# Second norm's full tiles turned by DMA, odd-width transfers in two, first loads issued ahead of the branch

## The edit

In eight parts. (1) The second norm's tiles whose rows are a multiple of 16 (the 128-row ones) are turned by a transposing DMA from SyncE's queue straight into `hT`, and the gain is multiplied in place; the 120- and 102-row tiles are still turned on TensorE. (2) Transfers of 102 rows are made as 96 and 6 rows; those of 128 and 120 rows stay whole. (3) The first x tile, the constants, the second x tile and the two GpSimd operations of the identity come ahead of the branch, in both programs; the rest of the x tiles stays behind it. (4) The gate constants are computed after the first norm of the first block, and on even cores the late constants wait for the fourth x tile. (5) `act` is laid out by slab and block, part of it in `misc`; the arena is 288 bytes smaller and `u` starts at one address in both programs. (6) The weights lie in memory in each program's order of loading. (7) The odd program merges its streams in another way. (8) The scheduler picks banks by other rules: on even cores it keeps an aligned pair of banks free, on odd ones it prefers a bank whose partner is held.

```diff
+    def mark(self):
+        self.pre = [o.i for o in self.ops if o.eng in ("sp", "pool")]
+        for i in self.pre:
+            self.ops[i].prio = i - 1e6
...
-    def schedule(self, nbanks, window=48, hold=6.0):
+    def schedule(self, nbanks, strict, window=48, hold=6.0):
...
-                t = max(bank_free[k:k + n])
-                if best is None or t < best[0]:
-                    best = (t, k)
-            return best
+                if strict and not oldest:
+                    rest = [h or k <= j < k + n for j, h in enumerate(held)]
+                    if not any(not rest[j] and not rest[j + 1] for j in range(0, nbanks, 2)):
+                        continue
+                key = (not strict and n == 1 and not held[k ^ 1] and not oldest, max(bank_free[k:k + n]))
+                if best is None or key < best[0]:
+                    best = (key, k)
+            return None if best is None else (best[0][1], best[1])
...
     def run(E, e):
+        known = {}
+        odd.run(E, e, known, 0)
         pid = E.partition_id()
         with E.If(pid & 1):
-            odd.run(E, e)
+            odd.run(E, e, dict(known), 1)
         with E.Else():
-            even.run(E, e)
+            even.run(E, e, dict(known), 1)
...
+def row_cuts(w):
+    if max(k for k in range(1, 17) if w % k == 0) >= 12:
+        return [(0, w)]
+    m = w // 16 * 16
+    return [(0, m), (m, w)]
+
+
+def rows_start(E, out, in_):
+    made = [E.dma_start(out=out[a:z, :], in_=in_[a:z, :]) for a, z in row_cuts(out.shape[0])]
+    return made if len(made) > 1 else made[0]
...
-        UO = O_OG + 16384 if odd else O_MG
+        UO = 16 * max(TOK_EVEN, TOK_ODD)
...
+        act_off = {}
+        at = {"arena": 0, "misc": 0}
+        for j in range(22):
+            for b in range(NB):
+                sp = "arena" if at["arena"] + 2 * TB[b] <= ARENA else "misc"
+                act_off[j, b] = (sp, at[sp])
+                at[sp] += 2 * TB[b]
...
         load_more()
         P.dma("sp", lambda E: E.dma_start(out=cst[:], in_=cst_d), writes=[b_cst], chan=b_cst, nbytes=20000)
-        for _ in range(3):
-            load_more()
-
+        load_more()
         idf, b_idf = U[:].rearrange("p h d -> p (h d)")[:, 0:128], b_U
         P.op("pool", lambda E: E.memset(idf, 0.0), writes=[b_idf])
...
+        P.mark()
+        for _ in range(2):
+            load_more()
...
+        def dma_transp(xs, b_xs, gcol, dst, b_dst, t, w):
+            out = dst[:, :, t * w:(t + 1) * w]
+            P.dma("sp", lambda E: E.dma_start_transpose(out=out, in_=xs), reads=[b_xs], writes=b_dst, chan=cyc("dtr", ch_tr),
+                  nbytes=524288)
+            tt(out, out, cst[:, gcol:gcol + 8].rearrange("p (c o) -> p c o", o=1).to_broadcast([128, 8, w]), ALU.mult,
+               b_dst + [b_cst], b_dst)
...
-                        transp(xs_[0:CH, :], b_xs, G2, hTs[b], [b_hT[b][tm]], tm, CH)
+                        (dma_transp if CH % 16 == 0 else transp)(xs_[0:CH, :], b_xs, G2, hTs[b], [b_hT[b][tm]], tm, CH)
...
             drain(norm_gen(hTs[0], mn(0)))
+            gate_consts()
             load_next([xm[5], xm[6], xm[7], xm[7]], 4)
-            late_consts()
+            late_consts([xm[3]])
...
-            merge((seq(halo_gen(), conv_gen(0, P1S)), 26.0), (npre(3), 2.5))
-            merge((seq(pf_gen(3), pt_gen(2), pv_gen(3)), 16.2), (norm_gen(hTs[1], mn(1)), 2.5))
-            merge((conv_gen(1, P1S), 23.4), (npre(4), 2.5))
-            merge((seq(pf_gen(4), pt_gen(3), pv_gen(4)), 16.2), (norm_gen(hTs[2], mn(2)), 2.5))
-            merge((conv_gen(2, P1S), 23.4), (norm_gen(hTs[3], mn(3)), 2.5), (pt_gen(4), 2.5))
+            merge((seq(halo_gen(), conv_gen(0, P1S)), 26.0), (seq(npre(3), norm_gen(hTs[1], mn(1))), 5.0))
+            merge((conv_gen(1, P1S), 23.4), (seq(pf_gen(3), pt_gen(2), pv_gen(3)), 12.5), (seq(npre(4), norm_gen(hTs[2], mn(2))), 5.0))
+            merge((conv_gen(2, P1S), 23.4), (seq(pf_gen(4), pt_gen(3), pv_gen(4)), 12.5), (norm_gen(hTs[3], mn(3)), 2.5))
+            drain(pt_gen(4))
...
-        P.schedule(8)
+        P.schedule(8, not odd)
```

More of the change, by code:

```diff
@@ L34 @@
 KB = 1024
-ARENA = 88 * KB + 288
+ARENA = 88 * KB
 HT_BYTES = 16 * max(TOK_EVEN, TOK_ODD)
@@ L107 @@
     __slots__ = ("i", "eng", "fn", "deps", "dur", "chan", "nbytes", "aset", "vbs", "nsucc", "succ", "need", "ready",
-                 "fin", "pos", "extra", "prio")
+                 "fin", "pos", "extra", "prio", "nd")
 DMA_RATE = 310.0e3
@@ L122, in __init__ @@
         self.lead = 0
+        self.pre = []
         for e in ENGS:
@@ L137, in _add @@
         o.extra = []
+        o.nd = 1
         o.prio = o.i - self.lead
@@ L172, in op, with dma @@
         self._add(eng, fn, reads, writes, dur, aset, None, 0)
-    def dma(self, eng, fn, reads=(), writes=(), chan=None, nbytes=524288):
+    def dma(self, eng, fn, reads=(), writes=(), chan=None, nbytes=524288, nd=1):
         if chan.dsem is None:
@@ L178, in dma @@
         self._add(eng, fn, reads, writes, 0.6 if eng == "pool" else 0.1, None, chan.dsem, nbytes)
-    def schedule(self, nbanks, window=48, hold=6.0):
+        self.ops[-1].nd = nd
+    def mark(self):
[3 more added lines that the diff above has]
+    def schedule(self, nbanks, strict, window=48, hold=6.0):
         ops = self.ops
@@ L201, in schedule @@
         left = len(ops)
+        pre_left = {e: sum(1 for i in self.pre if ops[i].eng == e) for e in ENGS}
+        pre_set = set(self.pre)
         for o in ops:
@@ L226, in schedule @@
                 cand = sorted(avail[e], key=lambda i: ops[i].prio)[:window]
+                if e == "pe" and head_pe < len(pend_pe) and pend_pe[head_pe] in avail[e] and pend_pe[head_pe] not in cand:
+                    cand.append(pend_pe[head_pe])
+                if pre_left[e]:
+                    first = min(i for i in self.pre if ops[i].eng == e and ops[i].fin is None)
+                    cand = [i for i in cand if i == first]
                 rows = []
@@ L255, in schedule @@
             avail[e].remove(i)
+            if i in pre_set:
+                pre_left[e] -= 1
             for v in o.vbs:
@@ L302, in number @@
                 if o.chan is not None:
-                    cnt[o.chan] = cnt.get(o.chan, 0) + 16
+                    cnt[o.chan] = cnt.get(o.chan, 0) + 16 * o.nd
                     self.val[i] = (o.chan, cnt[o.chan])
@@ L307, in number, with run @@
                     self.val[i] = ("P_" + e, n)
-    def run(self, E, e):
+    def run(self, E, e, known, part):
         ops, val = self.ops, self.val
-        known = {}
         own = "P_" + e
-        for i in self.order[e]:
+        npre = sum(1 for i in self.pre if ops[i].eng == e)
+        for i in self.order[e][:npre] if part == 0 else self.order[e][npre:]:
             o = ops[i]
@@ L327, in run @@
             if o.chan is not None:
-                o.fn(E).then_inc(self.sems[o.chan], 16)
+                made = o.fn(E)
+                for z in made if o.nd > 1 else [made]:
+                    z.then_inc(self.sems[o.chan], 16)
             else:
                 o.fn(E).then_inc(self.sems[own], 1)
-        if e == "sp":
+        if e == "sp" and part == 1:
             for b in self.finals:
@@ L341, in emit_both @@
     even.number()
+    assert odd.pre == even.pre
+    for i in odd.pre:
+        assert odd.val[i] == even.val[i] and odd.ops[i].deps == even.ops[i].deps
     def run(E, e):
+        known = {}
+        odd.run(E, e, known, 0)
         pid = E.partition_id()
         with E.If(pid & 1):
-            odd.run(E, e)
+            odd.run(E, e, dict(known), 1)
         with E.Else():
-            even.run(E, e)
+            even.run(E, e, dict(known), 1)
     @block.tensor
@@ L663, in pair, with act_v @@
             return tokpair(i)[0][:, 0:2 * T], pair_b[i, T]
[L665 to L674, removed]
+        act_off = {}
[5 more added lines that the diff above has]
+                at[sp] += 2 * TB[b]
+        assert at["misc"] <= 6144
+        act_b = [[reg(f"act{j}_{b}", *act_off[j, b], 2 * TB[b]) for b in range(NB)] for j in range(22)]
+        def act_v(j, b):
+            sp, o_ = act_off[j, b]
+            return (arena if sp == "arena" else misc)[:, o_ // 2:o_ // 2 + TB[b]]
         c1s = []
@@ L703, in load_next @@
             slot_of[name] = s
-            idx = names.index(name)
+            idx = nxt["i"] - 1
             parts = SLABS[name]
@@ L746, in load_more @@
                 k = n % NX
-                P.dma("sp", lambda E: E.dma_start(out=xt1[k][0:w_, :], in_=x_d[row:row + w_, :]), reads=[xgate[n]] if n in xgate else [],
+                P.dma("sp", lambda E: rows_start(E, xt1[k][0:w_, :], x_d[row:row + w_, :]), reads=[xgate[n]] if n in xgate else [], nd=len(row_cuts(w_)),
                       writes=[b_xt1[k], xm[n]], chan=b_xt1[k])
@@ L770, in build_prog, with gate_consts @@
         P.op("dve", lambda E: E.tensor_copy(out=ident[:], in_=idf), reads=[b_idf], writes=[b_ident])
```

(67 more changed lines are left out.)

## The program it belongs to

```python
h = rmsnorm(x, norm_mix_g[l])
proj = h @ w_in[l]
q_raw, f_raw, i_raw, g_raw, c_gate, b_gate, xb, gate_a, gate_b = jnp.split(proj, offsets, axis=-1)
y_a = hgrn2_mixer(q_raw, f_raw, i_raw, g_raw, lb_all[l], hg_norm_g[l]) @ w_branch_a[l]
y_b = short_conv_mixer(c_gate, b_gate, xb, conv_w[l]) @ w_branch_b[l]
merged = jax.nn.sigmoid(gate_a) * y_a + jax.nn.sigmoid(gate_b) * y_b
x = x + merged @ w_out[l]                       # (B, L, 1024)
h2 = rmsnorm(x, norm_ffn_g[l])                  # the second norm
x = x + swiglu(h2, w_ffn_gate[l], w_ffn_up[l], w_ffn_down[l])
return rmsnorm(x, norm_final_g)
```

## Baseline

| what | value |
|---|---|
| time, median of 3 runs | 1013.63 us (1013.42 to 1047.32) |
| profiled execution: its time, span of its slowest core (core 4) | 1016.44 us, 1014.9 us |
| spans of the even cores 0, 2, 4, 6 | 1011.2, 1010.7, 1014.9, 1011.0 us |
| spans of the odd cores 1, 3, 5, 7 | 1011.2, 1012.0, 1009.9, 1009.5 us |
| core 4 busy: TensorE, VectorE, ScalarE | 974.9 us (96%), 435.5 us (43%), 376.3 us (37%) |
| load of an x1 tile, from issue to landing (median) | 4.4 us |

### Profiler output for the unedited kernel

How to read it: one execution, slowest core, us unless ns; L and a number is a source line. 1 busy time by engine, 2 the same in 40 slices (tenths; PEclk the granted TensorE clock), 3 DMA queues, 4 the chain that set the end, 5 groups by cost and what they waited for, 6 DMA issues and landing times.

```text
span 1014.9 us, 15424 instructions; the slowest of 8 cores (1009.5 to 1014.9 us)
## 1 busy us (share of the span) xinstructions
PE 974.9 (96%) x5574; PEld 526.6 (52%) x5574; DVE 435.5 (43%) x678; ACT 376.3 (37%) x668; POOL 24.6 (2%) x52
## 2 busy tenths in 40 slices
PE   0889999999999999999999999999999999999997
PEld 0435646455556554455555645555464655444455
DVE  3535467776877664566544212122221212223223
ACT  3434285948586742445534111111111111111112
POOL 2000000000000000000000000000000000000000
PEclk9999999999999999999999999999999999999999
DMA  6982405100003544334387040203003053323112
GB/s 125 237 199 46 79 1 94 33 1 2 1 1 55 113 97 112 116 119 140 124 176 150 1 84 1 43 1 64 21 5 79 2 125 125 125 106 119 63 63 59
DMA packets 18947, 78.74 MB, mean 78 GB/s; under 512 B 2224, under 2 KB 2224, under 8 KB 15792
## 3 DMA queue, kind: packets, MB, share of 16 engines
q0 software_dynamic: 6336, 33.03, 18.5%
q1 hardware_dynamic: 12393, 44.38, 13.2%
q10 hardware_dynamic: 135, 0.25, 0.1%
HBM read 93.05 MB, written 17.63 MB: 109 GB/s over the span
## 4 chain that ended last, share of the span: by engine, by line
PE 90%; DMA 4%; ACT 2%; issue 2%; DVE 1%; SPq 1%; POOL 0%; ACTq 0%; DVEq 0%; POOLq 0%
PE pf L830 60%; PE pf L1454 16%; PE pf L841 10%; DMA ring<-wall 3%; DMA ring<-xall 1%; ACT arena L806 1%; PE pf L859 1%; PE pf L1079 1%; SPq L747 0%; ACT L806 0%; PE pf L1254 0%; PE pf L1256 0%; PE pf L1215 0%; PE pf L1234 0%; PE pf L1304 0%
## 5 line engine op out<-in xcount | busy, mean ns | idle before, releaser
L830 PE MATMUL pf<-hT,ring 128*128 128x384 bf16 (+2 forms) x3200 | 607.8, 346 | 6.4 <-DMA ring<-wall 3.2
L830 PEld LDWEIGHTS pf<-hT,ring 128*128 128x128 bf16 x3200 | 311.9, 98 | 273.2 <-issue 11.3
L1454 PE MATMUL pf<-ring,arena 128*128 128x512 bf16 (+2 forms) x735 | 159.8, 373 | 0.0
L806 ACT ACTIVATE rtmp<-pf 128x512 f32<-128x512 f32 (+2 forms) x114 | 59.9, 531 | 203.2 <-PE pf L830 196.5
L1454 PEld LDWEIGHTS pf<-ring,arena 128*128 128x128 bf16 (+1 forms) x735 | 76.2, 105 | 78.1
L810 DVE TENSOR_TENSOR arena<-rtmp,pf 128x512 bf16<-128x512 f32 (+2 forms) x85 | 51.7, 609 | 143.1 <-PE pf L830 129.5
L806 ACT ACTIVATE arena<-pf 128x512 f32<-128x512 f32 (+11 forms) x145 | 77.7, 572 | 75.5 <-PE pf L830 68.8
L830 PE MATMUL pf<-arena,ring 128*128 128x512 bf16 (+2 forms) x320 | 70.8, 345 | 1.5 <-ACT arena L806 1.4
L806 ACT ACTIVATE rtmp<-hT 128x1024 bf16<-128x1024 f32 (+3 forms) x19 | 18.4, 967 | 130.7 <-DVE hT L810 130.7
L841 PE MATMUL pf<-ring,hT 128*128 128x512 bf16 (+1 forms) x272 | 62.6, 379 | 0.0
L806 ACT ACT_TABLE_LOAD x44 | 56.5, 1283 | 6.6 <-DVE sso L1262 3.7
(11 more groups left out here) (101 smaller groups left out, 572.9 us busy)
## 6 DMA issues: line engine op xcount, KB each, us to landing
ring<-wall POOLq DMA_DIRECT2D x24, 1024.0 KB, 11.4
ring<-xall SPq DMA_DIRECT2D x14, 512.0 KB, 8.7
arena<-xall SPq DMA_DIRECT2D x14, 512.0 KB, 4.4
x1spill<-arena SPq DMA_DIRECT2D x14, 512.0 KB, 3.0
hT<-x1spill SPq DMA_DIRECT2D x14, 512.0 KB, 4.4
out<-hT SPq DMA_DIRECT2D x14, 512.0 KB, 2.6
ring<-wall POOLq DMA_DIRECT2D x12, 256.0 KB, 10.6
ring<-wall POOLq DMA_DIRECT2D x6, 512.0 KB, 5.8
```

What stands on the lines that cost most here:

```text
L806: P.op("act", lambda E: E.activation(out=rs(out), in_=rs(in_), func=func, **kw), reads=reads, writes=writes, dur=dur, aset=ASET[func] if f ...
L830: last = E.matmul(pb(bk)[:, 0:ncol], lhsT=sl[:, o_:o_ + 128], rhs=rhs[:, c, :], start=(c == 0), stop=(c == kc - 1))
L1454: last = E.matmul(pb(bk)[0:CH, 0:w], lhsT=act_v(c)[:, r0:r0 + CH], rhs=rl[c], start=(c == 0), stop=(c == 21))
```

## Timing with the edit

The edit saved 0.8% of the run time.

The time went from 1013.63 to 1005.18 us (medians). The ratio is 0.992, with a 95% interval from 0.99 to 0.9939. The profiled execution's slowest core is now core 6 with 1003.3 us; the even cores' spans are 1001.7, 1001.8, 1000.1 and 1003.3 us, the odd cores' 998.1, 998.3, 994.8 and 995.7 us. The odd cores won more (13.1 to 15.1 us between the two profiled executions), but after the change an even core ended last in each of four executions. Before it, neither kind did so regularly: in 21 further executions of the kernel before, an odd core ended last in 12 and an even one in 8.

What follows compares the result with a forecast made beforehand. The prediction took TensorE on the even cores, the slowest, as the bound where the change acts. It subtracted 7.5 us for transposes and 4 us for the start from 1013.6 us, giving 1002 us, range 995 to 1011.

Steps and rivals of the forecast that it cites:

- 14 tiles at 0.54 us make 7.5 us: Second norm, even cores: 14 tiles of 128 rows leave TensorE's full stream for the DMA, saving 7.5 us.
- Loads ahead of the branch win 4 us: Start of the kernel: even cores issue x tiles 4.6 us earlier, ahead of the branch; taken as 4 us.
- The odd cores' parts do not matter, since the even cores end last: Odd cores: split 102-row transfers and new stream order shorten only cores that do not end last; nothing charged.
- No other term: Whole kernel: only the second norm's 7.5 us and the start's 4 us were subtracted from 1013.6 us.
- The way to the other side: Second norm: transposing transfers delay spill stores and x loads; TensorE waits 1.2 us for each of 14 tiles, ending at 1019 us.

## Review

### Why the prediction was right, and which terms were mis-sized

The main cause of the gain is what was predicted: 14 tiles of the second norm left TensorE's stream on the even cores (and 12 on the odd ones), in a stage where TensorE has no idle time. TensorE's last stretch here means the time from the last matmul of the step that adds the intra-chunk term, near 350 us, to the last one of the down projection, near 1000 us. With the transposes put back and all else of the change kept, the kernel took 1011.03 us, and the last stretch on the even cores grew by 6.1 us; with the transposes moved to the DMA and nothing else changed, the kernel took 1007.33 us, and the same stretch shrank by 6.1 us. The forecast was 1002 us, 1.1% faster; the kernel came to 1005.18 us, 0.8% faster. Of 8.45 us, 6.1 are this. That the forecast came so close has some luck in it: both of its terms were too large, and a part of the change that it put at nothing won 1.6 us.

- *14 tiles at 0.54 us make 7.5 us.* The mechanism held, the size did not: 6.1 us, or 0.44 us a tile. The 0.54 us came from TensorE's busy time, and that counts the end of each row of transposes (a single one is recorded with 219 ns), which the next matmul overlaps. The chain of core 6 of the kernel before shows what a tile takes of the stream (start, duration, what):

```profile
411.19 0.89 PE pf L859 x16
412.09 0.05 issue
412.14 2.54 PE pf L830 x11
```

  16 transposes, two tiles, take 0.89 us before the next matmul starts, 0.445 us a tile; 14 x 0.445 = 6.2 us. That is 0.89 / 16 = 56 ns from start to start, at a granted clock of 1.00, its upper level (2.4 GHz). The Trainium skill, in "TensorE: Matmul & The Clock Gate", section "Wait — 56ns, not 53.3ns?", gives 55.6 ns for a 128-column matmul back to back at that level; the trace agrees.

- *Loads ahead of the branch win 4 us.* This step was too large. The first x tile did leave 4 to 6 us earlier on the even cores, but with the loads put back behind the branch the kernel took 1007.06 us, so they are worth about 2 us. The prediction took the time of the first issue for the time of the start, and it read that issue from the core that was latest (7.17 us; 5.03 to 6.07 us on the other even cores). The norm of the first block needs four tiles, and the third still left behind the branch, at 9.0 us. Moving the third and fourth ahead too did not help (1006.21 us): GpSimd's first weight load behind the branch then came at 11.4 to 12.7 us, not at 8.3 to 9.3 us, though that this is the whole reason is not shown. And from 30 to 60 us the DMA engines are as busy as before (0.97 against 1.00); on the slowest core TensorE's matmuls at 55.17 us still waited for a weight transfer of 16.77 us.

- *The odd cores' parts do not matter, since the even cores end last.* This premise did not hold. In the profile from which it was read, core 4 ended last because it had begun late: the first matmul of the intra-chunk step came at 157.1 us there and at 151.6 to 153.3 us on the other even cores. In 21 further executions of the kernel before, the slowest odd core ended last in 12. So the odd cores had to gain as much as the even ones. The transposes that left them did a part of it: their spans went from 1010.0 us in the mean to 1002.2 us with the transposes moved and nothing else, and to 996.2 us with the whole change. With only the transposes and the bank rule of the next point, the odd cores ended last in three of four runs, at up to 1006.7 us. Which of the odd cores' own parts (the new merge, the split transfers, their bank rule) did the rest was not tried.

- *No other term.* One was left out. The rule that keeps a pair of PSUM banks free on the even cores shortens TensorE's stream by 1.6 us: from the first matmul of the intra-chunk step to the last one of the down projection it took 845.0 us without the rule and 843.4 us with it, and the kernel without it took 1008.9 us. The rule changes the order of the work: the middle stretch, from the first to the last matmul of the intra-chunk step, is shorter with it (196.7 against 200.9 us), and the last one is longer (646.6 against 644.1 us). A part of the 1.6 us is seen in TensorE's waits on core 2 from 200 to 410 us (waiting line and what it waited for: us in all, times, longest). Before:

```profile
PE pf L830 <- ACT arena L806: 3.2, 4, 1.4
PE pf L927 <- DVE Gd L810: 0.5, 1, 0.5
PE pf L1254 <- DVE misc L1219: 0.4, 1, 0.4
```

  After:

```profile
PE pf L877 <- ACT arena L853: 3.3, 3, 1.3
```

  That is 4.1 us of waits before and 3.3 us after, on core 6 as on core 2. The other half of the 1.6 us is not placed.

- *The way to the other side* was that the transposing transfers would hold up the spill stores and x loads behind them, until TensorE ran dry. Its price, 1.2 us of waiting a tile, was set without a row to read it from. It did not happen: they landed in 3.2 us in the median, and TensorE was busy for 144.98 of the 145 us from 410 to 555 us.

In the measured gain 6.1 us (transposes) and 1.6 us (bank rule) are shown on every even core. What is left of 8.45 us, 0.75 us by the medians, goes to the start and to a clock that no longer falls. It is no more than the spread of the kernel before, which took 1012.33 to 1013.78 us in 21 further executions, and how it is shared out is not settled.

Nor is it settled why the early loads' 2 us do not show on top. The kernel with all but these loads gained 5.9 us (1007.06 against 1012.97 us for the kernel before in the same series), less than the 7.7 us of transposes and bank rule; so other parts of the change seem to put the start back by about as much as the loads win. Which ones is open: the bank rule, added to the transposes alone, put the first matmul of the intra-chunk step about 2.5 us later, but taken out of the whole change it did not bring it forward (152.7 against 151.6 us in the mean), in one execution each.

### What to carry to other kernels

Price work that leaves a full engine by the chain of waits, from the start of that work to the start of what follows it, and not by its busy time: here 0.445 against 0.54 us a tile. A load issued some 5 us earlier wins those 5 us only if no other load, branch or full queue stands before the first use; count what the first use needs, and look at which of those comes last. When the slowest cores gain, look at how far behind the others are, for they cap it; and look at more than one execution, since here another kind of core ended last in most of them.

### What the runs showed of the hardware that was not expected

Reading the core's number ahead of the branch took longer while x tiles were under way. GpSimd reads it in two steps; these are the second steps on core 0 (duration in ns three times, start in us), with nothing, two x tiles and four x tiles issued ahead:

```profile
L372 POOLq TENSOR_LOAD <-partition_id x1: 490/490/490, 2.0 to 2.0; - x1
```

```profile
L372 POOLq TENSOR_LOAD <-partition_id x1: 2098/2098/2098, 2.9 to 2.9; - x1
```

```profile
L372 POOLq TENSOR_LOAD <-partition_id x1: 2540/2540/2540, 3.7 to 3.7; - x1
```

So GpSimd has the number at about 2.5, 5.0 and 6.2 us, and its first weight load came at 6.38, 8.47 and 12.60 us. With nothing ahead it was past the branch by 3.08 us, where it clears a buffer; with tiles ahead this work stands in front of the branch, and the weight load is the first operation behind it. On SyncE the first step of the read took 2.83 us with two tiles ahead, against 0.85 us in the kernel before. What fills the time from the read to the weight load the profile does not show.

The granted clock fell on some cores and not on others after the same waits. Windows of core 0 from 320 to 350 us before, with the change, and with the change but the old bank rule (columns as in the windows above):

```profile
320.00:350.00 30.00, 27.30 (x183) 17.18 (x182) 18.88 (x34) 22.88 (x38) 1.58 (x3) 0.94 0.57 107
```

```profile
320.00:350.00 30.00, 28.72 (x210) 19.00 (x208) 23.52 (x43) 20.78 (x36) 1.62 (x3) 1.00 0.57 107
```

```profile
320.00:350.00 30.00, 27.31 (x170) 17.05 (x169) 17.09 (x31) 23.85 (x37) 1.58 (x3) 0.94 0.70 132
```

Before, cores 0 and 2 have a mean of 0.94 there, a mix of 2.4 and 1.2 GHz, and cores 4 and 6 have 1.00, with the same kinds of waits of TensorE in it (on core 2 they are 0.52, 0.47 and 1.43 us, on core 6 0.51, 0.47 and 1.43 us). From the first to the last matmul of the intra-chunk step it took 202.6 and 202.3 us on the first two and 200.9 us on the others, so a fall costs about 1.5 us. With the shorter waits of the changed kernel no even core fell in the profiled execution.

A transposing transfer is not as cheap by the byte as a plain one. It moves 128 x 1024 x 2 bytes, 256 KB, in 3.2 us to landing, where a spill store of 512 KB took 2.9 us. The load on the DMA engines shows it too: on core 6 from 410 to 555 us the changed kernel has a share of 0.65 at 161 GB/s, and with only the transposes put back 0.51 at 137 GB/s, so 24 GB/s of transposing cost 0.14, where 137 GB/s of plain transfers cost 0.51. The Trainium skill, in "Advanced Engine Details and Errata", section "X-Bar Transpose (TRN2)", has transposing DMAs as fast as regular ones; by these rows they are slower, and TensorE waited for none of them.
